# Fixed experts in the first blocks of two mixture-of-experts stages, and their up weights loaded in the router

## The edit

The blocks of the first turn get fixed experts: the wide one expert 0, and in the first stage the three narrow ones experts 1 to 3. For that the router counts expert 0 in wide blocks only, at least one, and experts 1 to 3 of the first stage with at least one narrow block. SyncE sends for the first four up pieces of these experts in the router phase, into the ring. In the second stage the down weights of the first wide block are sent for in that block's own place, and no longer after the up weights of the first narrow block. The tables grow by two narrow slots and one turn.

```diff
+FIRST_NARROW = {NARROW1: NARROW1, NARROW2: 0}
-NARROW_SLOTS = 62
+NARROW_SLOTS = 64
-MAX_TURNS = {NARROW1: 14, NARROW2: 30}
+MAX_TURNS = {NARROW1: 15, NARROW2: 31}
...
 # router_phase, SyncE
                 sp.dma_start(wr[:], w_src).then_inc(s["w"], 16)
+                for j in range(RING):
+                    sp.dma_start(k.ring[:, j, :], up[j, :, :]).then_inc(k.first_up[name][j], 16)
...
 # router_phase, VectorE
+                dve.tensor_copy(limit[:], bc(k.c("thresh"), E))
+                dve.memset(least[:], 0.0)
+                dve.drain()
+                for g in range(2):
+                    for j in range(4):
+                        dve.memset(limit[:, 4 * g + j, 0:1], float(P * j) if j else -1.0)
+                if FIRST_NARROW[narrow]:
+                    dve.memset(least[:, 1:1 + FIRST_NARROW[narrow]], 1.0)
...
-                run(dve.tensor_tensor(blk[:], bm(cnt[:], 8), bc(k.c("thresh"), E), ALU.is_gt))
+                run(dve.tensor_tensor(blk[:], bm(cnt[:], 8), limit[:], ALU.is_gt))
                 run(dve.tensor_reduce(num[:], blk[:].rearrange("p (g j) e -> p g e j", g=2), AX.X, ALU.add))
                 run(dve.tensor_tensor(num[:, 0, :], num[:, 0, :], num[:, 1, :], ALU.subtract))
+                if FIRST_NARROW[narrow]:
+                    run(dve.tensor_tensor(num[:, 0, :], num[:, 0, :], least[:], ALU.max))
...
 # expert_phase (first stage: the ring's seats in the order of the blocks)
-            up_slot = lambda v, j: k.ring[:, v, :]
+            up_slot = lambda v, j: k.ring[:, place(v), :]
...
-                    load_up(v, u, first, e)
+                    if not first or place(v) > FIRST_NARROW[narrow]:
+                        load_up(v, u, first, e)
                     if bias is not None:
                         load_bias(v, u, first, e)
                     if ND == 1:
                         load_down(v, u, first, e)
-                    elif not first or v != WIDE:
+                    elif first and v == WIDE:
+                        load_down(WIDE, 0, True, e)
+                    elif not first or v != 0:
                         pv, pu = before(v, u)
-                        load_down(pv, pu, first and pv == WIDE, expert(pv, pu))
+                        load_down(pv, pu, False, expert(pv, pu))
```

More of the change, by code:

```diff
@@ L67 @@
 RING = 4
+UPS = 6
 PIECE = KT * 512
@@ L185, in __init__ @@
         self.cleared = nc.alloc_semaphore("slots_cleared")
+        self.first_up = {r: [nc.alloc_semaphore(f"{r}_first_up{j}_in") for j in range(n)] for r, n in (("rt1", RING), ("rt2", UPS))}
         self.phase_sems = []
@@ L1213, in output_phase, with router_phase @@
     k.end()
-def router_phase(k, name, t, w_src, n_logits, top, b_row, hier, narrow, gain, shift):
+def router_phase(k, name, t, w_src, n_logits, top, b_row, hier, narrow, gain, shift, up):
     nc = k.nc
@@ L1233, in router_phase @@
         far = sb("far", [P, NT, E])
+        limit, least = sb("limit", [P, 8, E]), sb("least", [P, E])
         pos, sl = sb("pos", [P, NT, E]), sb("sl", [P, top, NT])
@@ L1447, in router_phase, with expert_phase @@
     k.end()
-def expert_phase(k, name, t, up, down, bias, ff, narrow):
+def expert_phase(k, name, t, up, down, bias, ff, narrow, up_in):
     nc = k.nc
@@ L1470, in expert_phase @@
     at_place = lambda p: WIDE if p == 0 else p - 1
-    UPS = 6
     def up_seat(v, j):
@@ L1515, in expert_phase @@
         b_clear = k.sem(f"{name}_b_clear")
-        up_in = [k.sem(f"{name}_up{j}_in") for j in range(UPS if ND == 2 else narrow + 1)]
         down_in = [k.sem(f"{name}_down{j}_in") for j in range(ND if ND == 2 else narrow + 1)]
@@ L1537, in load_up @@
                                 sp.wait_ge(s["up_mm"][v], u * 1)
-                            sem = up_in[v]
+                            sem = up_in[place(v)]
                         src = up[bass.ds(e * NU + j, 1), :, :]
@@ L1672, in up_products @@
                         else:
-                            pe.wait_ge(up_in[v], u * 16 + 16)
+                            pe.wait_ge(up_in[place(v)], u * 16 + 16)
                         if not first and r < rounds(pv):
@@ L2635, in two_blocks @@
             return k
-        router_phase(k, "rt1", t, a["w_rt"], 4 + E, TOP1, k.r("b_rt"), True, NARROW1, g(1), lambda kk: k.mod1[:, 24 + kk:25 + kk])
+        router_phase(k, "rt1", t, a["w_rt"], 4 + E, TOP1, k.r("b_rt"), True, NARROW1, g(1), lambda kk: k.mod1[:, 24 + kk:25 + kk], a["up1"])
         if stop == "router1":
             return k
-        expert_phase(k, "ex1", t, a["up1"], a["down1"], None, FF1, NARROW1)
+        expert_phase(k, "ex1", t, a["up1"], a["down1"], None, FF1, NARROW1, k.first_up["rt1"])
         combine_phase(k, "cb1", t, TOP1, lambda kk: k.mod1[:, 40 + kk:41 + kk], p_in2 + RING, None)
@@ L2676, in two_blocks @@
             return k
-        router_phase(k, "rt2", t, a["w_rt2"], E, TOP2, k.r("b_rt2"), False, NARROW2, g(3), lambda kk: k.mod2[:, 24 + kk, 0:1])
+        router_phase(k, "rt2", t, a["w_rt2"], E, TOP2, k.r("b_rt2"), False, NARROW2, g(3), lambda kk: k.mod2[:, 24 + kk, 0:1], a["up2"])
         if stop == "router2":
             return k
-        expert_phase(k, "ex2", t, a["up2"], a["down2"], a["bias_up2"], FF2, NARROW2)
+        expert_phase(k, "ex2", t, a["up2"], a["down2"], a["bias_up2"], FF2, NARROW2, k.first_up["rt2"])
         combine_phase(k, "cb2", t, TOP2, lambda kk: k.mod2[:, 40 + kk, 0:1], 0, a["bias_down2"], a["out"])
```

## The program it belongs to

```python
# block 1: top 2 of the 8 experts of one group, experts of width 256
for e in range(N_EXPERTS):                       # 32
    hid = jax.nn.silu(t @ w_gate[e]) * (t @ w_up[e])
    out = out + combine[:, e:e + 1] * (hid @ w_down[e])

# block 2: top 4 of 32, experts of width 1024, with biases
logits = xt @ router_w + router_b
top_val, top_idx = lax.top_k(logits, 4)
gates = jax.nn.softmax(top_val, axis=-1)
hb = x_pad[toks] @ w1[e] + b1[e]                 # toks: the tokens that chose expert e
g_part = jnp.minimum(hb[..., ::2], 7.0)
u_part = jnp.clip(hb[..., 1::2], -7.0, 7.0)
act = g_part * jax.nn.sigmoid(1.702 * g_part) * (u_part + 1)
y = act @ w2[e] + b2[e]                          # weighted by the gate, added to its token
```

## Where the time went without the edit

| what | value |
|---|---|
| time, median of 3 runs | 2957.38 us (2951.84 to 2959.6) |
| profiled execution, its own time | 2959.89 us |
| its span in the profile | 2958.2 us |
| granted TensorE clock, mean of the span | 0.921 |
| PE busy | 2606.9 us, 88% |
| DVE busy | 1125.0 us, 38% |
| DMA moved | 743.00 MB, mean 251 GB/s |
| largest group: L1680, up products of wide blocks | 405.6 us |
| turns run, from the counts of instructions | 8 in the first expert stage, 11 in the second |

### Its profile

The page is one execution under the profiler, slowest core; times in us unless marked ns, Lnnn a source line. Parts: engine busy times, 40 slices in busy tenths (PEclk is TensorE's granted clock), DMA queues, the critical chain, the costliest instruction groups (busy, mean ns, idle before and its releaser), DMA issues. The chain is left out here.

```text
span 2958.2 us, 30431 instructions
## 1 busy us (share of the span) xinstructions
PE 2606.9 (88%) x10846; PEld 1370.3 (46%) x10846; DVE 1125.0 (38%) x2185; ACT 465.6 (16%) x1018; POOL 385.1 (13%) x495
## 2 busy tenths in 40 slices
PE   6999788894888679989999957999999999999985
PEld 2446688642444355557644433433433334333333
DVE  3855565483111165538612052222222222222225
ACT  2212211111111121146311010000000000000002
POOL 0000143001222200008600001000000000000002
PEclk9996799796999979989999978999999999999995
DMA  7536600455999650010131009999999999999954
GB/s 286 221 114 230 219 1 1 153 191 198 424 424 425 281 213 32 1 57 30 63 112 57 0 30 388 424 427 426 422 416 427 426 419 426 419 427 418 418 246 151
DMA packets 122944, 743.00 MB, mean 251 GB/s; under 512 B 10216, under 2 KB 47080, under 8 KB 84152
## 3 DMA queue, kind: packets, MB, share of 16 engines
q1 hardware_dynamic: 104184, 680.30, 56.4%
q0 software_dynamic: 18672, 61.55, 5.5%
HBM read 675.23 MB, written 66.58 MB: 251 GB/s over the span
## 5 line engine op out<-in xcount | busy, mean ns | idle before, releaser
L1680 PE MATMUL bank<-ring,ex_xt 128*128 128x512 f32 x912 | 405.6, 605 | 29.8 <-ACT ex_xt L1755 20.7
L1680 PEld LDWEIGHTS bank<-ring,ex_xt 128*128 128x128 f32 x912 | 175.0, 194 | 248.3 <-issue 236.0
L1689 PE MATMUL bank<-ring,ex_xt 128*64 128x256 f32 (+1 forms) x1472 | 245.3, 486 | 20.5 <-ACT ex_xt L1755 15.4
L1724 PE MATMUL bank<-ex_spare,ex_at 128*64 128x512 f32 x544 | 221.6, 636 | 37.2 <-DMA hT<-in_down 37.2
L1724 PE MATMUL bank<-hT,ex_at 128*64 128x512 f32 x352 | 176.0, 659 | 0.0
L1689 PEld LDWEIGHTS bank<-ring,ex_xt 128*64 128x64 f32 x1472 | 109.8, 138 | 141.9 <-issue 105.3
L1614 POOL DMA_DIRECT2D xs<-ex_yn x92 | 50.3, 547 | 815.0 <-DVE ex_yn L1824 813.7
L1689 PE MATMUL bank<-ex_spare,ex_xt 128*64 128x512 f32 x704 | 155.4, 594 | 1.1
L1724 PEld LDWEIGHTS bank<-ex_spare,ex_at 128*64 128x64 f32 x544 | 64.7, 146 | 176.2 <-issue 174.2
L2041 PE MATMUL bank<-hT,ring 128*128 128x512 f32 x320 | 142.9, 601 | 3.9 <-ACT hT L2091 3.9
L1769 ACT ACTIVATE ex_sg<-ex_hb 128x256 f32<-128x256 f32 x92 | 38.3, 416 | 641.5 <-DVE ex_hb L1811 641.5
(11 more groups left out here) (501 smaller groups left out, 3932.3 us busy)
## 6 DMA issues: line engine op xcount, KB each, us to landing
ring<-in_up SPq DMA_DIRECT2D x125, 2048.0 KB, 25.2
ex_spare<-in_up SPq DMA_DIRECT2D x44, 2048.0 KB, 25.4
ex_spare<-in_down SPq DMA_DIRECT2D x34, 2048.0 KB, 17.1
hT<-in_down SPq DMA_DIRECT2D x34, 2048.0 KB, 18.6
ex_spare<-in_down SPq DMA_DIRECT2D x33, 1024.0 KB, 21.2
xs<-rn SPq DMA_DIRECT2D x1, 32256.0 KB, 96.7
ring<-in_w_in SPq DMA_DIRECT2D x14, 2048.0 KB, 12.8
ring<-in_w_ada SPq DMA_DIRECT2D x12, 2048.0 KB, 8.6
```

Source lines behind the costliest of these rows:

```text
L1680: last = nc.tensor.matmul(k.ps[r][:, :], xt[:, kk * P:(kk + 1) * P], w[:, kk, :], **f)
L1689: last = nc.tensor.matmul(k.ps[r][o:o + HALF, 0:w.shape[-1]], xt[:, c:c + HALF], w, **f)
L1724: last = nc.tensor.matmul(k.ps[4][o:o + HALF, :], at[:, c:c + HALF], w(h)[:, f, cols(h)], start=f == 0, stop=f == FK - 1)
```

## A guess before measuring

In both expert stages the weight stream (DMA full at 425 and 423 GB/s) and TensorE were taken to run neck and neck. Gains of 12 us and 4 us gave 2957.4 - 16 = 2941 us, range 2921 to 2957.

## Timing with the edit

Run time went down by 0.57%.

The changed kernel takes 2940.17 us (median of 5 runs, 2939.43 to 2941.62), the kernel before 2957.38 us; the ratio is 0.9943, with a 95% interval of 0.9929 to 0.9956. That is 17.2 us less, and the forecast was 2941 us.

The account below looks back on a forecast made before the run.

Parts of the forecast that it names:

- The ceiling of 40 us, 20 per stage: Both expert stages: moving 8.4 MB of up weights per stage into the routers saves at most 20 us of stream each.
- the idle DMA that takes part of it back: Expert stages: no new up weights can be sent before first products free a seat, so part of the 20 us returns.
- The first stage at 12 us: First expert stage: gain of 12 us from up-weight waits of 9.2 + 5.1 us, some cold-clock time and the gather.
- the cold clock behind such waits: First expert stage: the earlier stock can also remove some cold-clock time behind the up-weight waits; no size of its own.
- The second stage at 4 us from its waits for down weights: Second expert stage: 37.2 us of down-weight waits recur along all eleven turns; only 4 us gained.
- less contention for the gather: First expert stage: the token gather, which TensorE waits for, meets less contention, giving some 3 us.
- the sum of 16 us: Whole kernel: 12 us from the first stage plus 4 us from the second, taken off 2957.4 us.
- The lead of that stage's weight stream, spent in the first turn or two: Second expert stage: a lead of six up seats is used up in the first turn or two, hence only 4 us.
- No added turn: Expert stages: fixed experts might add a turn, 89 us in the second stage, giving about 3030 us; the forecast time includes none.

## Afterwards

### Why the prediction was right, and where its terms were not

**The main cause.** The kernel is 17.2 us faster because the first up weights of both expert stages travel in the routers, where the DMA engines were nearly idle (share 0.13 before, 0.61 after in the first one). With the preload alone taken out, and the fixed experts kept, the ratio to the kernel before was 1.0007 (0.9998 to 1.0016): the rest of the change is worth nothing without it. The gain reaches the end by two ways of about equal size. The token gather of the first wide block is slowed less, or not at all, by weights in the DMA engines: 2.4 us in the first stage, 7.2 in the second. And the first stage's weight stream is ahead, so that four of its eight turns run without a wait for weights and not only one: 8.1 us.

**The ceiling of 40 us, 20 per stage, and the idle DMA that takes part of it back: right.** The forecast took the stream's time for the preloaded bytes as the most that could be gained, and expected part of it back because new up weights need a free seat. In the 21.1 us after the first product of the first stage the DMA engines moved 403 GB/s before and 230 GB/s after, because no seat was free to send into: SyncE stood 17.4 us until TensorE had read the first one. The missing 173 GB/s over 21.1 us are 3.7 MB, 8.6 us of the stream. From the gather's issue to the first product they had moved 1.1 MB less than before (336 GB/s in 11.8 us against 355 in 14.2), another 2.5 us. As an estimate from these rates, some 9 of the 20 us of lead are left, and 8.1 arrived. These are the two windows from the first product on (the last number is GB/s), first the kernel before:

```profile
720.90:742.00 21.10, 20.03 (x93) 10.79 (x95) 2.09 (x4) 3.65 (x7) 2.35 (x5) 0.93 1.01 403
```

and the changed one:

```profile
718.90:740.00 21.10, 20.02 (x83) 10.48 (x85) 2.09 (x4) 3.65 (x7) 1.53 (x4) 0.88 0.67 230
```

**The first stage at 12 us: right in kind, somewhat large.** It gave 10.5 us: 2.4 in the gather, where 3 were taken, and 8.1 in the turns, where the waits for up weights fell from 14.3 to 8.0 us. The forecast also named the cold clock behind such waits. A wide up product behind a wait of some 3 us took 8.80 us, at a mean granted clock of 0.81 (in the kernel before it was 0.50, the 1.2 GHz level, from 828 to 829 us), and 7.1 us at 1.00 without it; there were three of these before and two after, which is 1.7 of the 8.1 us. With the preload in the first router alone the kernel was 9.8 us faster (ratio 0.9967).

**The second stage at 4 us from its waits for down weights: the step that failed.** The forecast let a lead of the weight stream shorten TensorE's waits for down weights, and counted less contention for the gather in the first stage only, as a small term. Those waits were 37.2 us before and 36.6 after. What the stage gained, 7.2 of 8.1 us, was the gather, from 11.83 to 4.65 us. The forecast overlooked that with the up weights gone the bias heads SyncE's queue, that the bias waits for VectorE to clear a tile, and that nothing large is sent for until 4.8 us after the gather. Two runs show that this is the cause. With the down weights put ahead of the bias the gather took 11.81 us again, and 6.4 of the stage's 8.1 us were lost. With the first stage's down weights held until its gather had landed, that gather took 4.26 us, and the stage became 3.0 us shorter still. So the sum of 16 us met the measured 17.2 in part by luck: in the two profiles, whose spans differ by 18.3 us, one term was 1.5 us too large and the other 4.1 us too small.

**The lead of that stage's weight stream, spent in the first turn or two: right, but worth less than 4 us.** TensorE waits ten times for the narrow blocks' down weights. Only the first of these waits became shorter (4.17 to 1.55 us); the other nine take 33.0 us before and 35.0 after, and from one wait's end to the next it is 94.1 to 94.7 us in both kernels. What was gained at the first wait is kept over the turns. Counted from the first use of the gathered rows (1790.95 us before, 1773.61 after), the first wait ends after 171.9 us before and 169.4 after, the tenth after 1022.2 and 1019.9: 2.5 us ahead, then still 2.4. These are the first products behind the first and the tenth wait, in the kernel before:

```profile
1962.87 0.96 PE L1724 MATMUL bank<-ex_spare,ex_at 128*64 128x512 f32 x1 [4.17 <-DMA hT<-in_down]
...
2813.18 1.09 PE L1724 MATMUL bank<-ex_spare,ex_at 128*64 128x512 f32 x1 [3.19 <-DMA hT<-in_down]
```

and in the changed one:

```profile
1943.00 0.61 PE L1741 MATMUL bank<-ex_spare,ex_at 128*64 128x512 f32 x1 [1.55 <-DMA hT<-in_down]
...
2793.49 1.09 PE L1741 MATMUL bank<-ex_spare,ex_at 128*64 128x512 f32 x1 [3.44 <-DMA hT<-in_down]
```

More than half of it goes behind the tenth wait. The narrow products there took 8.5 us before, at a mean granted clock of 0.82, and 9.8 us after, at 0.71, both behind a wait of over 3 us, and the end of the span is 1.0 us ahead. Behind the first three of these waits the kernel before shows 0.70 to 0.80, so this clock also varies without the change, and the 1.0 us is one execution's figure. In the two runs without the second router's preload, from the first use to the end takes 1168.6 and 1169.3 us, 2.3 and 3.0 us more than in the changed kernel.

**No added turn: right, as a bet.** The fixed experts could have added one, which the forecast priced at 89 us in the second stage, and no row ahead of the result could tell. The counts of the wide and narrow up products and of the bias copies are unchanged (x912, x1472, x34).

The gather moves 128 rows of 4 KB, 0.52 MB. The Trainium skill, page "DMA: Bandwidth & Descriptors", section "Queues, rings and completion order", says that each DMA engine takes turns between the queue rows that have work. The runs agree as far as they go: the gather took 11.08 us with 12.6 MB sent for in the same microseconds, and 11.81 us with 4.2 MB at its issue and 4.2 MB more 6 us later, so it did not stand in line behind all of the weights (12.6 MB are 29.6 us at 425 GB/s), and it did not pass them either.

What stays open is how those turns are shared out, by the bytes or by the size of the transfers: the runs change both at once.

### What to carry to other kernels

A preload into an idle stretch is worth what the waits behind it lose, not the bytes over the bandwidth: here 40 us of transfers became 17 us, and nearly 10 of those came from a small gather that found fewer weights in the DMA engines, or none. When a stage's first work waits for a small transfer, look at what is sent for beside it; weights that are needed later can wait until it has landed (3.0 us in one stage here). A lead in a stream is kept only as far as there are buffers to send into, so price it by the turns that it lets run at the other engine's pace (33.2 against some 35.7 us).

### What the runs showed of the hardware

A gather of 0.52 MB took 4.26 to 4.65 us from issue to first use when no weights were sent for until it had landed (three gathers), 8.1 to 8.8 us beside 4.2 MB in transfers of 1 MB (three), and 11.1 to 11.8 us beside 8.4 to 16.8 MB of which the larger transfers were 2 MB (six). The forecast had some 3 us for this; the gather lost up to 7, and about as much beside 8.4 MB as beside 16.8.
